# Decay-gate chain of a gated DeltaNet layer moved from the query/key units to the value/gate units

### What is the reference?

```python
def gated_deltanet(h, conv_buf, s0, w_qkv, w_conv, w_ab, dt_bias, a_log, w_g, o_norm_g, w_out):
    bsz, t, _ = h.shape
    qkv, new_buf = causal_dwconv(h @ w_qkv, conv_buf, w_conv)
    qkv = jax.nn.silu(qkv)
    hk = GDN_HEADS * GDN_DK
    q = l2norm(qkv[..., :hk].reshape(bsz, t, GDN_HEADS, GDN_DK)) * (GDN_DK ** -0.5)
    k = l2norm(qkv[..., hk:2 * hk].reshape(bsz, t, GDN_HEADS, GDN_DK))
    v = qkv[..., 2 * hk:].reshape(bsz, t, GDN_HEADS, GDN_DV)
    ab = (h @ w_ab).astype(F32)
    beta = jax.nn.sigmoid(ab[..., :GDN_HEADS])
    g = -jnp.exp(a_log.astype(F32)) * jax.nn.softplus(ab[..., GDN_HEADS:] + dt_bias.astype(F32))
    o, s_new = chunk_gated_delta(q, k, v, g, beta, s0)
    gate = jax.nn.silu(h @ w_g).reshape(bsz, t, GDN_HEADS, GDN_DV)
    o = rmsnorm(o, o_norm_g) * gate
    return o.reshape(bsz, t, GDN_HEADS * GDN_DV) @ w_out, new_buf, s_new
```

### What was edited?

In the last layer, the steps of the decay chain leave the programs of the query/key units. On ScalarE, exp and ln stand behind the first value/gate half, the copy of the transposed gates and the sigmoid behind the third, the square roots behind the fourth, two exponentials behind the fifth, the copy of the columns behind the sixth. VectorE's and TensorE's parts are placed to match (TensorE's behind value/gate units 5, 7 and 11). The loops change with it: query/key units 4 to 15 are a loop, and all value/gate units are written out. SyncE issues the last four value/gate weight loads ahead of the stores of the rows, where they stood behind them; the stores now stand between those and the first two loads of the output weights.

```diff
--- before.py
+++ after.py
@@ -373,7 +373,7 @@
...
         G_READY, RW_READY, RN_READY, ROWS_READY = 3, 4, 5, 6
-        GT_READY, RW_READY_A = 5, 7
+        LN_READY, GT_READY, SQRT_READY, RW_READY_A, COLS_READY = 3, 4, 7, 9, 10
         PAIR_STEPS = 10
@@ -481,9 +481,9 @@
...
                             load(name, l, b, k)
-                    gdn_stores()
                     for k in range(SLOTS):
                         load(name, l, 3, k)
+                    gdn_stores()
                     load("d_out", l, 0, 0)
@@ -1032,45 +1032,38 @@
...
                         l2_sum(0, 0)
-                for k in range(4):
-                    in_unit(u0 + 4 + k, k)
-                    l2_sum(k + 1, (k + 1) % 2)
-                    if k == 0:
+                with pe.Fori(1, 4) as b:
+                    for k in range(4):
+                        in_unit(b * 4 + (u0 + k), k)
+                        l2_sum(b * 4 + (k - 3), (k + 1) % 2)
+                u0 = START["d_vg", 3]
+                for k in range(16):
+                    in_unit(u0 + k, k % 4)
+                    if k < 3:
+                        l2_sum(13 + k, (k + 1) % 2)
+                    if k == 5:
                         pe.wait_ge(consts, ZEROS)
...
                         turn(mixb[2], G1).then_inc(ab_t, 1)
-                    if k == 2:
+                    if k == 7:
                         pe.wait_ge(ab_a, GT_READY)
...
                         ins.then_inc(ab_t, 1)
-                with pe.Fori(2, 4) as b:
-                    for k in range(4):
-                        in_unit(b * 4 + (u0 + k), k)
-                        l2_sum(b * 4 + (k - 3), (k + 1) % 2)
-                u0 = START["d_vg", 3]
-                for k in range(8):
-                    in_unit(u0 + k, k % 4)
-                    if k < 3:
-                        l2_sum(13 + k, (k + 1) % 2)
-                    if k == 3:
+                    if k == 11:
                         pe.wait_ge(ab_v, RW_READY)
...
                         turn(mixb[2], RW).then_inc(ab_t, 1)
-                    if k == 6:
                         pe.wait_ge(ab_v, RN_READY)
                         turn(mixb[0], rnc, w=16).then_inc(ab_t, 1)
-                with pe.Fori(2, 4) as b:
-                    for k in range(4):
-                        in_unit(b * 4 + (u0 + k), k)
+                pe.wait_ge(ab_v, ROWS_READY)
+                pe.wait_ge(ab_a, COLS_READY)
                 for i in range(1, 6):
...
                 pe.wait_ge(qk_ready, 24)
-                pe.wait_ge(ab_v, ROWS_READY)
-                pe.wait_ge(ab_a, 10)
@@ -1539,17 +1532,7 @@
...
                 qk_history(1, 1, 1)
-                act.wait_ge(consts, ZEROS)
-                act.wait_ge(ab_v, 1)
-                nc.scalar.activation(RW[0:32, 0:NT], AB[0:32, 0:NT], ACT.Sigmoid).then_inc(ab_a, 1)
-                act.wait_ge(ab_v, 2)
-                nc.scalar.activation(KD[:, 0:NT], KD[:, 0:NT], ACT.Exp, scale=-1.0).then_inc(ab_a, 1)
-                nc.scalar.activation(dc[:, 0:1], col("d_al"), ACT.Exp).then_inc(ab_a, 1)
-                act.wait_ge(ab_a, 2)
-                nc.scalar.activation(KD[:, 0:NT], KD[:, 0:NT], ACT.Ln, bias=ones[:, 0:1]).then_inc(ab_a, 1)
                 qk_body(0, True)
-                act.wait_ge(ab_t, 1)
-                nc.scalar.activation(gT, mixb[2][:, 0:TW], ACT.Copy).then_inc(ab_a, 1)
                 with act.Fori(1, 3) as b:
@@ -1581,25 +1564,34 @@
...
                 vg_half(0, 0)
+                act.wait_ge(ab_v, 2)
+                nc.scalar.activation(KD[:, 0:NT], KD[:, 0:NT], ACT.Exp, scale=-1.0).then_inc(ab_a, 1)
+                nc.scalar.activation(dc[:, 0:1], col("d_al"), ACT.Exp).then_inc(ab_a, 1)
+                act.wait_ge(ab_a, 1)
+                nc.scalar.activation(KD[:, 0:NT], KD[:, 0:NT], ACT.Ln, bias=ones[:, 0:1]).then_inc(ab_a, 1)
+                vg_half(0, 1)
+                vg_half(1, 0)
+                act.wait_ge(ab_t, 1)
+                nc.scalar.activation(gT, mixb[2][:, 0:TW], ACT.Copy).then_inc(ab_a, 1)
+                act.wait_ge(consts, ZEROS)
+                act.wait_ge(ab_v, 1)
+                nc.scalar.activation(RW[0:32, 0:NT], AB[0:32, 0:NT], ACT.Sigmoid).then_inc(ab_a, 1)
+                vg_half(1, 1)
+                act.wait_ge(l2sums, 16)
+                ns = mixb[0][:, 0:48].rearrange("p (c two) -> p c two", two=2)
+                rs = rnc.rearrange("p (c two) -> p c two", two=2)
+
+                nc.scalar.activation(rs[:, :, 0], ns[:, :, 0], ACT.Sqrt, scale=float(P), bias=dc[:, 1:2]).then_inc(ab_a, 1)
+                nc.scalar.activation(rs[:, :, 1], ns[:, :, 1], ACT.Sqrt, bias=eps[:, 0:1]).then_inc(ab_a, 1)
+                vg_half(2, 0)
                 act.wait_ge(ab_v, RW_READY)
...
                 nc.scalar.activation(RW[KDEC:KDEC + 32, 0:NT], KD[KDEC:KDEC + 32, 0:NT], ACT.Exp).then_inc(ab_a, 1)
-                vg_half(0, 1)
-                act.wait_ge(l2sums, 16)
-                ns = mixb[0][:, 0:48].rearrange("p (c two) -> p c two", two=2)
-                rs = rnc.rearrange("p (c two) -> p c two", two=2)
-
-                nc.scalar.activation(rs[:, :, 0], ns[:, :, 0], ACT.Sqrt, scale=float(P), bias=dc[:, 1:2]).then_inc(ab_a, 1)
-                nc.scalar.activation(rs[:, :, 1], ns[:, :, 1], ACT.Sqrt, bias=eps[:, 0:1]).then_inc(ab_a, 1)
-                vg_half(1, 0)
+                vg_half(2, 1)
                 act.wait_ge(ab_t, 3)
...
                                      ACT.Copy).then_inc(ab_a, 1)
-                vg_half(1, 1)
-                with act.Fori(2, 3) as b:
-                    vg_half(b, 0)
-                    vg_half(b, 1)
                 vg_half(3, 0)
@@ -2063,14 +2055,28 @@
...
-                qk_body(0, (0, 1))
-                dve.wait_ge(ab_a, 4)
+                qk_body(0)
+                with dve.Fori(1, 4) as b:
+                    S.enter(b, 1, 4 * 4)
+                    qk_body(b)
+                S.leave(1, 3)
+
+                def vg_half(b, x):
+
+                    uv, h = b * 4 + (START["d_vg", 3] + 2 * x), b * 2 + x
+                    qk_front(uv, b * 2 + (16 + x), 2 * x, x, b * 6 + (3 * x + 2))
+                    dve.wait_ge(unit_done, uv + 2)
+                    vec.tensor_tensor(tile_of(GT, h), acc[2 * x + 1][:, 0:NT], R[:, :], ALU.mult).then_inc(evac, 1)
+
+                vg_half(0, 0)
+                vg_half(0, 1)
+                dve.wait_ge(ab_a, LN_READY)
                 S.mark(vec.scalar_tensor_tensor(out=KD[:, 0:NT], in0=XG[:, 0:NT], scalar=0.0, in1=KD[:, 0:NT],
...
                 vec.tensor_scalar(G1[:, 0:NT], KD[:, 0:NT], dc[:, 0:1], -1.0, ALU.mult, ALU.mult).then_inc(ab_v, 1)
-                qk_body(0, (2, 3))
-                qk_body(1)
+                vg_half(1, 0)
+                vg_half(1, 1)
                 dve.wait_ge(ab_t, 2)
@@ -2080,38 +2086,21 @@
...
                 vec.tensor_copy(RW[GC:GC + 32, 0:NT], G1[GC:GC + 32, 0:NT]).then_inc(ab_v, 1)
-                with dve.Fori(2, 4) as b:
-                    S.enter(b, 2, 4 * 4)
-                    qk_body(b)
-                S.leave(2, 2)
-
-                def vg_half(b, x):
-
-                    uv, h = b * 4 + (START["d_vg", 3] + 2 * x), b * 2 + x
-                    qk_front(uv, b * 2 + (16 + x), 2 * x, x, b * 6 + (3 * x + 2))
-                    dve.wait_ge(unit_done, uv + 2)
-                    vec.tensor_tensor(tile_of(GT, h), acc[2 * x + 1][:, 0:NT], R[:, :], ALU.mult).then_inc(evac, 1)
-
-                vg_half(0, 0)
-                vg_half(0, 1)
-                dve.wait_ge(ab_a, 9)
+                vg_half(2, 0)
+                dve.wait_ge(ab_a, SQRT_READY)
                 vec.reciprocal(rnc, rnc).then_inc(ab_v, 1)
-                vg_half(1, 0)
-                dve.wait_ge(ab_a, 10)
+                vg_half(2, 1)
+                mneg = dmask[:, 6 * P:6 * P + 2 * TW]
+                S.mark(vec.tensor_scalar(mneg, mneg, 1e30, 1e30, ALU.mult, ALU.subtract))
+                dve.wait_ge(ab_t, 4)
+                vec.tensor_copy(RN[0:16, 0:NT], mixb[0][0:16, 0:NT]).then_inc(ab_v, 1)
+                vg_half(3, 0)
+                dve.wait_ge(ab_a, COLS_READY)
                 S.wait()
...
                                          c3[:, :, C_EG:C_EG + HEADS], ALU.mult))
-                vg_half(1, 1)
-                dve.wait_ge(ab_t, 4)
-                vec.tensor_copy(RN[0:16, 0:NT], mixb[0][0:16, 0:NT]).then_inc(ab_v, 1)
-                mneg = dmask[:, 6 * P:6 * P + 2 * TW]
-                S.mark(vec.tensor_scalar(mneg, mneg, 1e30, 1e30, ALU.mult, ALU.subtract))
-                with dve.Fori(2, 4) as b:
-                    S.enter(b, 2, 2 * 4)
-                    vg_half(b, 0)
-                    vg_half(b, 1)
-                S.leave(2, 2)
+                vg_half(3, 1)
                 dve.wait_ge(rows_stored, 48)
...
                 dve.wait_ge(gated, HEADS)
```

(15 more changed lines are left out.)

### Where does the old version spend its time?

How to read it: one execution, slowest core, us unless ns; L and a number is a source line. 1 busy time by engine, 2 the same in 40 slices (tenths; PEclk the granted TensorE clock), 3 DMA queues, 4 the chain that set the end, 5 groups by cost and what they waited for, 6 DMA issues and landing times.

```text
span 1634.3 us, 32514 instructions
## 1 busy us (share of the span) xinstructions
PE 1568.7 (96%) x10386; PEld 1516.7 (93%) x10386; DVE 808.7 (49%) x1758; ACT 713.1 (44%) x1364; POOL 1061.5 (65%) x994
## 2 busy tenths in 40 slices
PE   6999999999999999998999999899899999999997
PEld 5999999998999998885999999899888888999997
DVE  3355554015555314786555531575566676555402
ACT  5555444344444434224544433546433333544432
POOL 5557887754777678551777767666655555677674
PEclk9999999996999999999999999999999899999999
DMA  5334444533444655120466545543511224444353
GB/s 199 121 119 155 151 145 149 152 103 101 153 144 153 161 150 164 58 78 26 139 166 161 158 124 144 174 132 117 167 36 64 77 88 149 142 154 147 119 153 107
DMA packets 87740, 212.47 MB, mean 130 GB/s; under 512 B 25488, under 2 KB 33200, under 8 KB 87536
## 3 DMA queue, kind: packets, MB, share of 16 engines
q1 hardware_dynamic: 87664, 211.49, 42.6%
HBM read 201.80 MB, written 9.66 MB: 129 GB/s over the span
## 4 chain that ended last, share of the span: by engine, by line
PE 92%; DVE 4%; ACT 2%; issue 1%; DMA 1%; POOL 0%; DVEq 0%; SPq 0%; ACTq 0%; POOLq 0%
PE bank L768 25%; PE bank L769 25%; PE bank L770 25%; PE bank L980 3%; PE bank L1135 1%; PE bank L1113 1%; PE bank L1124 1%; DVE sq L2150 1%; PE bank L1021 1%; PE bank L1192 0%; DMA fst<-in_d_st 0%; PE bank L1206 0%; PE bank L1179 0%; PE bank L1207 0%; DMA raw<-in_a_in 0%
## 5 line engine op out<-in xcount | busy, mean ns | idle before, releaser
L574 POOL TENSOR_TENSOR wlo<-raw,whi 128x512 fp32r<-128x512 f32 (+3 forms) x404 | 462.8, 1146 | 425.0 <-ACT whi L1245 385.5
L768 PE MATMUL bank<-Gh,whi 128*128 128x320 f32 x1928 | 606.1, 314 | 21.5 <-DVE Gl L1716 15.9
L769 PE MATMUL bank<-Gl,whi 128*128 128x320 f32 x1928 | 598.4, 310 | 0.0
L770 PE MATMUL bank<-Gh,wlo 128*128 128x320 f32 x1928 | 598.3, 310 | 0.0
L576 POOL TENSOR_TENSOR wlo<-raw,whi 128x512 fp32r<-128x512 f32 (+2 forms) x404 | 480.5, 1189 | 0.0
L1245 ACT ACTIVATE whi<-raw 128x1024 fp32r<-128x1024 f32 (+3 forms) x404 | 375.6, 947 | 52.3 <-PE bank L770 41.6
L768 PEld LDWEIGHTS bank<-Gh,whi 128*128 128x128 f32 x1928 | 364.2, 189 | 26.1 <-issue 18.3
L769 PEld LDWEIGHTS bank<-Gl,whi 128*128 128x128 f32 x1928 | 364.5, 189 | 1.5
L770 PEld LDWEIGHTS bank<-Gh,wlo 128*128 128x128 f32 x1928 | 364.4, 189 | 0.0
L768 PE MATMUL bank<-Hh,whi 128*128 128x320 f32 x912 | 287.9, 316 | 8.0 <-DVE Hl L1709 5.9
L770 PE MATMUL bank<-Hh,wlo 128*128 128x320 f32 x912 | 284.9, 312 | 0.0
(11 more groups left out here) (335 smaller groups left out, 1824.3 us busy)
## 6 DMA issues: line engine op xcount, KB each, us to landing
raw<-in_f_up SPq DMA_DIRECT2D x176, 512.0 KB, 3.5
raw<-in_f_down SPq DMA_DIRECT2D x64, 384.0 KB, 3.2
raw<-in_f_down SPq DMA_DIRECT2D x64, 320.0 KB, 3.3
raw<-in_c_pw SPq DMA_DIRECT2D x24, 512.0 KB, 3.7
raw<-in_a_in SPq DMA_DIRECT2D x16, 512.0 KB, 3.8
raw<-in_d_qk SPq DMA_DIRECT2D x16, 512.0 KB, 3.7
raw<-in_d_vg SPq DMA_DIRECT2D x16, 512.0 KB, 3.7
raw<-in_a_out SPq DMA_DIRECT2D x8, 512.0 KB, 3.5
```

The source lines that it names most:

```text
L574: pool.tensor_tensor(wlo[k][:, 0:half], raw[k][:, 0:half], whi[k][:, 0:half].bitcast(F32), ALU.subtract).then_inc(half_ready, 1)
L768: nc.tensor.matmul(dst, wh, h, start=start and n == 0, stop=False)
L769: nc.tensor.matmul(dst, wh, lo, start=False, stop=False)
L770: ins = nc.tensor.matmul(dst, wl, h, start=False, stop=stop and end and n == len(tiles) - 1)
```

### What were the times without the change?

| | before |
|---|---|
| median of 3 runs | 1631.83 us |
| time of the profiled execution | 1636.0 us |
| its span, first to last instruction | 1634.3 us |
| TensorE matmul busy (PE) | 1568.7 us, 96% |
| VectorE (DVE) | 808.7 us, 49% |
| ScalarE (ACT) | 713.1 us, 44% |
| GpSimd (POOL) | 1061.5 us, 65% |
| mean granted TensorE clock | 0.974 |
| chain that ended last | PE 92%, DVE 4%, ACT 2% |

### Did it help?

Run time stayed within half a per cent, down by 0.36%.

The kernel after took 1627.7 us (median of 20 runs, 1621.95 to 1637.35), the kernel before 1633.61 us in as many; the ratio is 0.9964 with a 95% interval of 0.995 to 0.9978, some 5.9 us less (3.6 to 8.2). It lies in the stated range, and inside the half per cent.

The account below looks back on a forecast made before the run. The prediction took TensorE to set the time, held up at the query/key start by ScalarE's gate chain; 3.5 us from the earlier start and 1.3 us of clock sum to 4.8 us less, giving 1627.0 us, range 1623.8 to 1631.3 us.

Parts of the forecast that it names:

- the stated range: Whole kernel: predicted time 1627.0 us, range 1623.8 to 1631.3 us.
- the half per cent: Whole kernel: change within 0.5%, chance 0.89; faster by over 0.5% 0.06, slower by over 0.5% 0.05.
- a pause of TensorE that goes: Query/key start: TensorE's idle 3.47 us before its column sum at 1057.13 us, caused by ScalarE's late first Silu.
- one way in which the kernel would become slower: Value/gate units: ScalarE falls behind, each of four halves puts 1.7 us on TensorE; 6.8 us outweighs 4.8, time 1633.8 us.
- the clock term: Two 10 us windows around TensorE's pause: granted clock 0.89 and 0.94, 1.7 us at most, 1.3 us counted as won.
- The chain of decay-gate steps ahead of ScalarE's first Silu bounds the start of the query/key units: Query/key start: first Silu at 1055.05 us, convolution done at 1051.59 us; 3.46 us of it is the chain.
- All that follows comes 3.5 us earlier: From the first Silu on: it starts when its convolution is done, and all behind it comes 3.5 us earlier.
- The moved chain costs nothing beside the value/gate units: After the first gate Silu: about 6.1 us of ScalarE work fits narrowly in a 6.3 us gap; nothing added.
- The later stores: Stores of the rows, issued later: they should land before the row loads want them.
- The sum, 4.8 us: Whole gain: 3.5 us from the earlier start plus 1.3 us from the clock, 4.8 us.

### Why was the prediction right?

It forecast 4.8 us less, 3.5 us from a pause of TensorE that goes and 1.3 us from its clock, and named one way in which the kernel would become slower. The pause, its cause and the place for the moved work were right. The size of the clock term came out near what one pair of traces shows, but its reason didn't hold, and another trace has nearly twice as much.

**The chain of decay-gate steps ahead of ScalarE's first Silu bounds the start of the query/key units: right, and the main cause.** With the chain moved the kernel takes 0.9964 of its time (0.995 to 0.9978), about 5.9 us less. With the chain left in place and only its four table functions (a sigmoid, two exp, a ln) turned into copies, which gives the gates other values, it took 0.996 (0.9945 to 0.9975); with the new order of the stores alone 0.9992 (0.9975 to 1.0009). So the cause is the time that ScalarE spent in the chain there, and of that the three table loads of 1.28 us that the trace has ahead of the sigmoid, the first exp and the ln: they made the first Silu late, the weight split and the square behind it later, and TensorE stood idle for 3.47 us ahead of the column sum of that square. The Trainium skill's "ScalarE: Activation LUTs", section "What ACT_TABLE_LOAD costs", gives 1283 ns for the load, which agrees, and 1380 ns for a drain beside it, which these traces don't show: in the kernel before the sigmoid ends at 1049.98 us, the next load starts at 1050.00 us and its exp at 1051.30 us, so a switch took 1.3 us, and the measurement decides.

**All that follows comes 3.5 us earlier: right.** The fifth query/key unit starts 3.37 us earlier, counted from the last addition of the layer before (20.62 us against 23.99 us).

**The clock gives 1.3 us more: it does give time back, but the size was in part luck.** After its pause TensorE ran at half clock for a while (its matmuls 0.27 us apart, against 0.147 us at full clock), and the unit behind the pause took 4.91 us up to the next column sum; without the pause it took 3.59 us, 1.32 us less, at a granted clock of 1.00. The prediction read 1.7 us at most from the clock of the two windows of 10 us around the pause and kept 1.3 us of it, because a pause of about a microsecond was to remain. What remained was 0.33 us for a weight split, and it cost no clock: after the change both windows are at 1.00. The 1.7 us were more than could come back because the clock had already fallen by 1058.0 us in the kernel before, while TensorE went on with its weight tiles only at 1058.29 us; the column sum and the wait between cost the same in both kernels (1.16 us). And the size is not fixed. With the new order of the stores alone, which leaves the pause at 3.50 us, the same unit took 5.94 us, 2.35 us more than without the pause: 18 of its 24 matmuls ran at half clock, against 10 in the trace of the kernel before. The Trainium skill's "TensorE: Matmul & The Clock Gate", section "What's actually happening", says that the number of matmuls at the low clock at a kernel's start varies from run to run of the same kernel; behind this pause the two traces agree, with 10 and 18. No run here shows what sets the number. With idle table loads and activations put back ahead of the first Silu, the pause was 2.13 us, the same unit took 5.08 us, and the stage, from the last addition of the layer before to the first pair of heads, gave back 3.61 us of its gain.

**The moved chain costs nothing beside the value/gate units, though narrowly: right.** In its tightest place ScalarE is left 0.24 us of waiting, where the same Silu waited for 1.60 us before. The prediction had put the work at 6.1 us in a gap of 6.3 us; it was 6.0 us of 6.24 us. With copies there in place of the sigmoid, the two exp and the ln the stage takes 136.88 us, as it does with them. The later stores held nothing up: the row loads were released by GpSimd's last weight split. The way in which the kernel would have become slower, ScalarE falling behind in each half, did not come about: TensorE shows no wait for it there.

**The sum, 4.8 us: right in the stage of the two traces.** There it is 4.87 us (141.75 us against 136.88 us). Against the trace with the new order of the stores alone, which has the same pause and a longer stretch of low clock, it is 6.10 us. The 5.9 us of the whole kernel have an interval of 3.6 to 8.2 us and agree with either; how large the clock term is on average isn't shown.

**What the prediction left out.** The profiled execution of the kernel after was 1.3 us longer than that of the kernel before, although its stage was 4.87 us shorter. It came into the stage 1.91 us later, and the pairs of heads behind the stage took 185.78 us against 181.38 us, at a mean clock of 0.89 against 0.92 from 1200 to 1350 us. In six traces the pairs took either 181.4 to 181.7 us or 185.7 to 186.1 us, and both lengths came with the chain at either place. Three of the four traces with the new order of the stores have the long one, and neither of the two with the old order has; but the fourth has the short one, and with the new order alone the kernel took 0.9992 of its time (0.9975 to 1.0009), at most 1.5 us more, so that this order does not add over four microseconds as a rule. What sets which of the two an execution gets is open.

The new order of the stores was needed and free. Left ahead of the last value/gate loads, the stores would wait for rows that need those very loads.

### What carries over to other kernels?

Where an engine of small steps stands ahead of one that feeds TensorE, read the two ends: the end of what the consumer needs (here the last tap of the convolution) and its start; the difference is what moving the steps is worth, and if the clock falls behind the pause, the time that the next matmuls lose at half clock comes on top; that part differs from one execution to the next (1.3 us and 2.35 us here), so it is better given as a range. Move such steps to where the same engine waits for something else, and add up the busy time in each gap of that stretch, with the return to the old table counted. And compare stages between two fixed events, not spans: outside the stage the two executions differed by 6.3 us (1.91 us ahead of it and 4.40 us in the pairs), more than the 4.87 us that the stage gained. Even so, one trace of each kernel is little: two traces with the same pause had stages of 141.75 us and 142.98 us.

### What did the runs show of the hardware?

- A table load whose activation waits on another engine came in two orders. With the idle sigmoid it was done ahead of the wait (load at 1038.13 us, activation at 1040.30 us behind 0.90 us of waiting), with the same sigmoid in the kernel before it started behind the wait (load at 1048.22 us, behind 1.86 us of idle time). The one that came ahead of the wait made a pause of 2.13 us where the other made 3.47 us. Where a Silu waited for its convolution right behind its table load, the load came first each time. In the program the sigmoid of the kernel before has two waits ahead of it, the idle one a single wait; whether that is the reason isn't shown.
- The cost of a pause in clock does not follow from its length: a pause of 0.33 us cost none, one of 2.13 us cost 1.5 us in the unit behind it (5.08 us against 3.59 us), one of 3.47 us 1.3 us, and one of 3.50 us in another execution 2.35 us (5.94 us). With one trace of each, a part that goes with the length can't be told from the spread between executions.
- An exp and a ln one behind the other took a load each, 1.28 us both times.
